# Loading x for the last sum in parts, and storing the states behind the last weight

## The chip, the cores and the metric

The kernel runs on the 8 cores of one Trainium2 chip, on two dies of four cores each. Each core has TensorE (PE: matrix products; PEld is its weight load), VectorE (DVE), ScalarE (ACT), GpSimd (POOL) and SyncE (SP), which here only issues DMA transfers, all on one queue and in program order. The metric is the device time of one execution in microseconds, which is that of the slowest core. It was measured over three runs of the kernel before.

## What is computed

One layer of a hybrid streaming encoder is applied to a prompt of 2048 tokens (the first chunks of a new stream) and to 64 tokens of a running stream, with 1024 channels. Cut to what matters:

```python
h = rmsnorm(x, norm_w)
q, k, v, z_a, xbc, z_b, dt_raw, g_a, g_b = jnp.split(h @ w_in, ...)
attn = swa_prompt(q, k, v, ...)                   # window of 128 tokens, with sinks
xbc = causal_conv(xpad, conv_w, conv_b)           # -> xs, bm, cm
y, h_last = ssd_scan(xs, dt, a, bm, cm, h0)       # recurrent state per head
y = rmsnorm((y + d_skip * xs) * jax.nn.silu(z_b)) # in two groups
o_a = (attn * jax.nn.silu(z_a)) @ w_o_attn
o_b = y @ w_o_ssd
merged = jax.nn.sigmoid(g_a) * o_a + jax.nn.sigmoid(g_b) * o_b
x = x + merged @ w_out                            # the last sum
return x, new_k, new_v, new_conv, h_last
```

The last line but one is the sum that the change's title speaks of, and `h_last` (for the prompt and for the running stream) are the states.

## The kernel before

Each core owns 256 tokens of the prompt and 8 of the running stream (`DENSE` = 264 columns) and makes the recurrent state that reaches its tokens itself: the tokens ahead of its own (`PREV` = 1792 columns) are worked through in four passes, with the convolution and the state sums, for which only some of the weights are used. Channels lie on partitions, tokens in columns. x comes from `x_t`, which is stored with channels as rows; a row of 264 columns is 1056 bytes.

All products with weights go by tiles of 128 output channels, one of `STREAM`'s entries each: `("ob", 3, 0)` is tile 3 of the product with `w_o_ssd`. The order is v, k, q, zb, then the four passes (B and x tiles, in pass 1 also C), then za, ga with oa, gb, ob, and out. A tile is 1024 x 128 weights of 512 KB. For accuracy each weight and each input is split into a high and a low part, and a tile takes three products for each of 8 blocks of 128 channels, 24 in all (`project`, lines 1681 to 1683).

A weight goes through four hands. SP loads it (`load_w`, line 503) into one of `SLOTS` = 4 buffers, as soon as the tile four places earlier has been projected (the wait of line 501). ScalarE makes the high part (`high_w`, line 743), VectorE (for some tiles GpSimd) the low part (`low_w`, line 1175), and TensorE projects. ScalarE and VectorE have an order written out by hand, in which the work on weights stands between the work on the tiles' results. The results of the projections lie in PSUM banks, three of them in turn in this stage, and a bank has to be emptied before it is written again.

SP's order is written out by hand too, and is what the change touches. After the first loads it goes through `STREAM` from its fifth entry on: it issues the weight and behind some of them other transfers. Behind weight `("ob", 0, 0)` it stores the two states (lines 550 and 551, 512 KB each) when the last `s_state` is there. Behind weight `("ob", 2, 0)` it loads x for the last sum (line 555, 1056 KB, one transfer of 8 tiles), when the last `s_y` is there, since the buffer `y_out` holds other data of the scan until then. Behind the last weight come the eight stores of `y_t` (line 559), each behind VectorE's sum of its tile.

The last sum is `residual` (line 1513): VectorE takes the bank of tile `out f`, multiplies by 0.5, adds x from `y_out[:, f, :]` and writes to the same place. For f = 0 it waits for x. The tiles out 0 and out 1 are projected first up to their last block and then completed, so that both end at the same time.

Three buffers that the change uses are free at some time: `row_tile` (1024 columns) holds rows of x for their squares, all ten of them in pass 1 (line 747, counted by `rows_squared`); `column_sums` and `mean_sq` (516 columns each) hold what is needed to scale x for a pass, and the scaling of pass 4 is done within pass 3 (line 1212, counted by `scaled`). GpSimd's queue loads x for passes 3 and 4 and the inputs of the scan (1024 KB twice and smaller ones) between the passes.

Of the kernel before, what the change touches and what calls it, by code (L numbers as in the profile page):

```python
# [19 lines left out]
ALU = mybir.AluOpType  # L20
# [4 lines left out]
P = 128  # L25
D = 1024
KT = D // P
# [18 lines left out]
DENSE = OWN + MINE  # L46
# [3 lines left out]
PASSES = len(PASS_TILES)  # L50
# [6 lines left out]
HALO = CHUNK  # L57
# [10 lines left out]
for _p in range(2, PASSES + 1):  # L68
# [34 lines left out]
STREAM = (  # L103
    [("v", 0, 0), ("v", 1, 0), ("k", 0, 0), ("k", 1, 0)] + [("q", f, 0) for f in range(KT)]
    + [("zb", f, 0) for f in range(KT)])
# [25 lines left out]
XO = XCOLS - HO  # L131
BLOCKS = [("o", 0, HO - 2 * P, XO), ("o", HO - 2 * P, P, XO + HO - 2 * P), ("o", HO - P, P, XO + HO - P)]
OB = len(BLOCKS)
PASS_BLOCKS = {}
for _p in PASS_TILES:
# [7 lines left out]
ROW_ORDER = ([TILE_OF[2] + m for m in range(PASS_TILES[2])] + [TILE_OF[2] - 1]  # L143
             + [TILE_OF[3] + m for m in range(PASS_TILES[3] - 1)] + [TILE_OF[3] - 1]
             + [TILE_OF[4] + m for m in range(PASS_TILES[4] - 1)])
# [40 lines left out]
SEG_AT, EVAC_AT = {}, []  # L186
# [44 lines left out]
def build_program():  # L231
    nc = bass.Bass("TRN2", target_bir_lowering=False)

    def dram(name, shape, kind):
        return nc.dram_tensor(name, shape, FP32, kind=kind).ap()

    x_t = dram("x_t", [D, XCOLS], "ExternalInput")
# [20 lines left out]
    state_prompt = dram("state_prompt", [NSTATE, D], "ExternalOutput")  # L258
    state_sample = dram("state_sample", [NSTATE, D], "ExternalOutput")
# [6 lines left out]
    def sb(name, shape, dt=FP32):  # L266
        return es.enter_context(nc.sbuf_tensor(name, shape, dt))
# [7 lines left out]
    def sem(name):  # L275
        return es.enter_context(nc.semaphore(name))
# [15 lines left out]
    state = sb("state", [P, D])  # L292
    column_sums, mean_sq = sb("column_sums", [P, 2, BLOCK_COLS]), sb("mean_sq", [P, 2, BLOCK_COLS])
    spread = column_sums[:, :, :].rearrange("p i n -> p (i n)")
    row_tile, row_stats = sb("row_tile", [P, D]), sb("row_stats", [P, 4, len(ROW_ORDER)])
# [20 lines left out]
    def words(at, *shape, rows=P, of=shared):  # L316
        n = int(np.prod(shape))
        v = of[0:rows, at:at + n]
        if len(shape) == 1:
            return v  # L320
        names = "abcd"[:len(shape)]
        return v.rearrange(f"p ({' '.join(names)}) -> p {' '.join(names)}", **dict(zip(names, shape)))
# [53 lines left out]
    state_s = words(a.take(D), D, of=hp_f)  # L376
# [12 lines left out]

    merged_hi, merged_lo, merged_raw = at_hi[:, :, :], at_lo[:, :, :], at_raw  # L390
    y_out = words(2 * DENSE, KT, DENSE)

    ident, tri = consts[:, C_IDENT:C_IDENT + P], consts[:, C_TRI:C_TRI + P]
    head_mean, all_mean = consts[:, C_HEAD:C_HEAD + P], consts[:, C_MEAN:C_MEAN + P]
# [22 lines left out]
    S = {n: sem(n) for n in names}  # L417
# [4 lines left out]
    M = {n: sem("d_" + n) for n in dma_names}  # L422

    def proj_to(t):

        return SEG_AT[t] + len(PIECES[t])
# [4 lines left out]
    def bank_of(s):  # L431
        return banks[:, BANK_AT[s], :]
# [4 lines left out]
    def worked(buffer, c, n, lo):  # L437

        return wholes[buffer][lo][:, :, c:c + n]
# [55 lines left out]
    with es, nc.Block() as block:  # L495
        @block.sync
        def _(sp):
            def load_w(i):

                if i >= SLOTS:  # L500
                    sp.wait_ge(S["proj_done"], used_at[i - SLOTS])
                kind, n, _ = STREAM[i]
                sp.dma_start(w_raw[:, i % SLOTS, :, :].rearrange("p k n -> p (k n)"), w_tiles[FIRST_TILE[kind] + n])\
                    .then_inc(w_in[i % SLOTS], 16)

            def load_x(b):
                buffer, c, n, at = BLOCKS[b]
                sp.dma_start(worked(buffer, c, n, 0),
                             x_t[:, at:at + n].rearrange("(k p) n -> p k n", p=P)).then_inc(x_in[b], 16)

            load_x(0)
            sp.dma_start(consts[:, :], consts_in).then_inc(M["consts_in"], 16)
            sp.dma_start(params[:, :], params_in).then_inc(M["params_in"], 16)
            load_w(0)
            load_w(1)
            load_x(1)
            load_x(2)
            load_w(2)
            sp.dma_start(onehot, onehot_in).then_inc(M["rel_in"], 16)
            sp.dma_start(rel_table, rel_table_in).then_inc(M["rel_in"], 16)  # L520
            load_w(3)
            for b in PASS_BLOCKS[1]:
                load_x(b)
            for i in range(SLOTS, len(STREAM)):
                load_w(i)
                for b, t in zip(PASS_BLOCKS[2], (("zb", 4, 0), ("zb", 6, 0))):
                    if STREAM[i] == t:
                        load_x(b)
                if STREAM[i] == ("q", 7, 0):

                    sp.wait_ge(S["dve_emptied"], 2)
                    for g in range(NKV):
                        here, there = (slice(0, HEAD), slice(HEAD, P)) if g % 2 == 0 else (slice(HEAD, P), slice(0, HEAD))
                        sp.dma_start(k_n[there, g, :], k_n[here, g, :]).then_inc(M["k_doubles"], 16)
                if STREAM[i] == ("zb", 3, 0):
                    sp.wait_ge(M["k_doubles"], 16 * NKV)
                    sp.dma_start(k_prompt, k_n[0:HEAD, :, HALO + OWN - P:HALO + OWN]).then_inc(M["kv_out"], 16)
                    sp.dma_start(k_sample, k_n[0:HEAD, :, HO - SAMPLE:HO]).then_inc(M["kv_out"], 16)
                    sp.dma_start(v_prompt, v_win[:, UNITS - 2, :]).then_inc(M["kv_out"], 16)
                    sp.dma_start(v_sample, v_win[SAMPLE:P, UNITS - 1, :]).then_inc(M["kv_out"], 16)  # L540
                if STREAM[i] == ("x", 2, 2):
                    sp.wait_ge(S["tails_kept"], len(TAILED))
                    sp.dma_start(conv_tails, tails[:, :, :].rearrange("p c i -> p (c i)")).then_inc(M["conv_out"], 16)
                if STREAM[i] == ("x", 4, 2):

                    sp.wait_ge(S["acs_rows_kept"], 1)
                    sp.dma_start(acs_dram, acs_rows[:, :]).then_inc(M["acs_out"], 16)
                if STREAM[i] == ("ob", 0, 0):
                    sp.wait_ge(S["s_state"], 2 * 3)
                    sp.dma_start(state_prompt, state[:, :]).then_inc(M["state_out"], 16)  # L550
                    sp.dma_start(state_sample, state_s).then_inc(M["state_out"], 16)
                if STREAM[i] == ("ob", 2, 0):

                    sp.wait_ge(S["s_y"], 2 * 3)
                    sp.dma_start(y_out, x_t[:, XO + HALO:XO + HALO + DENSE].rearrange("(k p) n -> p k n", p=P))\
                        .then_inc(M["x_res_in"], 16)
            for f in range(KT):
                sp.wait_ge(S["dve_emptied"], EVAC_AT[SEG_AT["out", f, 0]][1])
                sp.dma_start(y_t[f * P:(f + 1) * P, :], y_out[:, f, :]).then_inc(M["y_out"], 16)
            sp.wait_ge(M["kv_out"], 16 * 4)  # L560
            sp.wait_ge(M["kept_out"], 16 * 2)
            sp.wait_ge(M["conv_out"], 16)
            sp.wait_ge(M["state_out"], 32)
            sp.wait_ge(M["y_out"], 16 * KT)

        @block.gpsimd
        def _(pool):
# [23 lines left out]
            def load_ssd_rows():  # L591

                pool.wait_ge(S["proj_done"], used_at[AT["x", KT - 1, PASSES - 1]])
                pool.wait_ge(M["acs_out"], 16)
                for u in range(OT + 1):
                    _, cols, _, c = unit(u)
                    pool.dma_start(acs_b[:, :, c:c + cols], acs_dram[:, c:c + cols].partition_broadcast(P))\
                        .then_inc(M[f"acs_in{u}"], 16)
                pool.dma_start(state_s, state_in).then_inc(M["state_s_in"], 16)
# [561 lines left out]
        def _(dve):  # L1161
# [346 lines left out]
            def residual(f):  # L1508
                t = ("out", f, 0)
                dve.wait_ge(S["proj_done"], proj_to(t))  # L1510
                if f == 0:
                    dve.wait_ge(M["x_res_in"], 16)
                dve.scalar_tensor_tensor(y_out[:, f, :], bank_of(SEG_AT[t])[:, 0:DENSE], 0.5, y_out[:, f, :], ALU.mult, ALU.add)\  # L1513
                    .then_inc(S["dve_emptied"], 1)
                dve.wait_ge(S["dve_emptied"], EVAC_AT[SEG_AT[t]][1])

# [4 lines left out]
            for at, n, factor in ((A_NORM, KT, -0.5), (A_QW, 1, -0.5 * HEAD ** -0.5), (A_KW, 1, -0.5), (A_SSDN, KT, -0.5)):  # L1521
                v = params[:, at:at + n]
# [55 lines left out]
            for i, t in enumerate(CONV_ORDER):  # L1578
                p, j = t[2], PASS_STEP[t]
# [76 lines left out]
            for f in range(KT):  # L1656
                low_w(AT["out", f, 0] + AHEAD)
                residual(f)
# [517 lines left out]
```

## Time and profile before

| | us |
|---|---|
| median of 3 runs | 651.15 (650.49 to 652.11) |
| the profiled execution | 650.3 |
| its span, slowest core (core 2) | 648.4 |
| spans of the eight cores | 636.5 to 648.4 |

On core 2, over its span of 648.4 us:

| engine | busy us | share |
|---|---|---|
| TensorE | 604.9 | 93% |
| its weight load | 579.3 | 89% |
| VectorE | 438.9 | 68% |
| ScalarE | 354.1 | 55% |
| GpSimd | 73.3 | 11% |

The span runs from a core's first to its last instruction; each core's times count from its own start. Busy time is what an engine's instructions took; issuing a transfer doesn't count as busy. The granted clock is TensorE's, as a share of its full speed. "a <- b" reads as "a waited for b", or for an instruction "output <- inputs". A chain of waits follows the work that ended last back from the end, at each step to what released it. The landing of a transfer is the time from its issue until its data is there. The profile calls the buffer of the weights `w_lo_f`, and `y_out` and other buffers cut from one large one `shared`; `hp_f` is another that holds several.

### The profile page before, as it was taken

To read this page: it belongs to the slowest core of one execution; us is meant where nothing else is said; L and a number is where in the kernel's file an instruction comes from. 1 tells how busy PE (TensorE), PEld (TensorE's weight loads), DVE (VectorE), ACT (ScalarE), POOL (GpSimd) and SP (SyncE) were. 2 spreads that over 40 slices of the span, in tenths; PEclk is the share of its full clock that TensorE was granted. 3 is DMA by queue.
4 is the path that set the end of the run, shared out by engine and by line. 5 is a ranking of instruction groups with operands and counts; after the bars stand their busy time and mean duration, and the time that the engine had idled before them with its cause. 6 is when DMAs were issued, how large, how long until landed. Compare 5 with 4: busy or idle time off the path is not lost.

```text
span 648.4 us, 13144 instructions; the slowest of 8 cores (636.5 to 648.4 us)
## 1 busy us (share of the span) xinstructions
PE 604.9 (93%) x4508; PEld 579.3 (89%) x4508; DVE 438.9 (68%) x777; ACT 354.1 (55%) x643; POOL 73.3 (11%) x115
## 2 busy tenths in 40 slices
PE   5998998899999999898999999899998989998797
PEld 4997998789999998788999999899996989998797
DVE  4769889605755856679667885867789783665654
ACT  3558658825566543676356644474494443463431
POOL 0130015411310004000100002000020110000000
PEclk9899999989999999989999999899997999999799
DMA  7644574223232316223252224632341524449353
GB/s 222 197 136 128 158 211 129 77 66 100 98 130 88 109 61 201 86 81 98 70 161 66 86 79 109 189 98 99 131 144 53 163 97 132 130 138 268 119 169 126
DMA packets 30944, 81.07 MB, mean 125 GB/s; under 512 B 3232, under 2 KB 13344, under 8 KB 30880
## 3 DMA queue, kind: packets, MB, share of 16 engines
q1 hardware_dynamic: 27248, 67.60, 33.3%
q0 software_dynamic: 3632, 12.64, 7.4%
q8 instruction: 37, 0.61, 0.4%
q14 instruction: 27, 0.22, 0.1%
HBM read 77.23 MB, written 2.73 MB: 123 GB/s over the span
## 4 chain that ended last, share of the span: by engine, by line
PE 63%; DVE 14%; issue 8%; ACT 8%; DMA 6%; DVEq 1%; SPq 0%; ACTq 0%; POOL 0%; POOLq 0%
PE banks L1681 16%; PE banks L1682 15%; PE banks L1683 15%; DMA w_lo_f<-w_tiles 4%; DVE shared L1348 3%; PE banks L1870 3%; DVE w_lo L1175 3%; PE banks L1857 2%; ACT w_hi L743 2%; DVE hp_f L1212 2%; DMA ho_hi_f<-x_t 2%; PE banks L1813 1%; PE banks L1814 1%; ACT shared L805 1%; PE banks L1692 1%
## 5 line engine op out<-in xcount | busy, mean ns | idle before, releaser
L1681 PE MATMUL banks<-hp,w_hi 128*128 128x258 f32 (+2 forms) x544 | 168.3, 309 | 5.9 <-DVE w_lo L1175 5.9
L1682 PE MATMUL banks<-hp,w_hi 128*128 128x258 f32 (+2 forms) x544 | 164.9, 303 | 0.0
L1683 PE MATMUL banks<-hp,w_lo 128*128 128x258 f32 (+2 forms) x544 | 164.6, 303 | 0.0
L1348 DVE SCALAR_TENSOR_TENSOR shared<-shared,params_sb 128x385 f32<-128x385 f32 (+3 forms) x126 | 96.0, 762 | 100.6 <-POOL shared L575 55.5
L743 ACT ACTIVATE w_hi<-w_lo_f 128x1024 fp32r<-128x1024 f32 x110 | 115.5, 1051 | 83.8 <-DMA w_lo_f<-w_tiles 78.5
L1175 DVE TENSOR_TENSOR w_lo<-w_lo_f,w_hi 128x1024 fp32r<-128x1024 f32 x103 | 127.0, 1234 | 48.4 <-ACT w_hi L743 47.3
L1681 PE MATMUL banks<-ho_hi,w_hi 128*128 128x264 f32 (+3 forms) x432 | 130.6, 302 | 2.3 <-DVE shared L1244 1.0
L1682 PE MATMUL banks<-ho_lo,w_hi 128*128 128x264 f32 (+3 forms) x432 | 126.2, 292 | 0.0
L1683 PE MATMUL banks<-ho_hi,w_lo 128*128 128x264 f32 (+3 forms) x432 | 126.1, 292 | 0.0
L1681 PEld LDWEIGHTS banks<-hp,w_hi 128*128 128x128 f32 x544 | 104.5, 192 | 6.8 <-issue 6.6
L1682 PEld LDWEIGHTS banks<-hp,w_hi 128*128 128x128 f32 x544 | 104.3, 192 | 0.0
L1683 PEld LDWEIGHTS banks<-hp,w_lo 128*128 128x128 f32 x544 | 104.2, 192 | 0.0
L1681 PEld LDWEIGHTS banks<-ho_hi,w_hi 128*128 128x128 f32 x432 | 81.4, 188 | 6.0 <-issue 5.4
L1682 PEld LDWEIGHTS banks<-ho_lo,w_hi 128*128 128x128 f32 x432 | 81.4, 189 | 0.7 <-issue 0.5
L1683 PEld LDWEIGHTS banks<-ho_hi,w_lo 128*128 128x128 f32 x432 | 81.1, 188 | 0.0
L840 ACT ACTIVATE shared<-banks 128x258 f32<-128x258 f32 (+3 forms) x72 | 29.8, 418 | 58.2 <-PE banks L1683 58.2
L854 ACT ACTIVATE shared<-shared,params_sb 128x385 f32<-128x385 f32 (+3 forms) x42 | 34.6, 823 | 8.4 <-ACT shared L840 7.2
L1681 PE MATMUL banks<-at_hi,w_hi 128*128 128x264 f32 x128 | 37.9, 296 | 1.1 <-DVE shared L1513 1.1
L866 ACT ACTIVATE shared<-shared 128x512 f32<-128x512 f32 (+1 forms) x40 | 22.9, 572 | 27.2 <-DVE shared L1348 27.1
L1682 PE MATMUL banks<-at_lo,w_hi 128*128 128x264 f32 x128 | 36.8, 288 | 0.0
L1683 PE MATMUL banks<-at_hi,w_lo 128*128 128x264 f32 x128 | 36.7, 287 | 0.0
L1870 PE MATMUL banks<-shared 128*128 128x128 f32 x224 | 31.4, 282 | 0.0
(245 smaller groups left out, 893.1 us busy)
## 6 DMA issues: line engine op xcount, KB each, us to landing
w_lo_f<-w_tiles SPq DMA_DIRECT2D x110, 512.0 KB, 3.6
row_tile<-x_rows POOLq DMA_DIRECT2D x10, 512.0 KB, 3.9
hp_f<-x_t SPq DMA_DIRECT2D x2, 1032.0 KB, 12.8
hp_f<-x_t POOLq DMA_DIRECT2D x2, 1032.0 KB, 12.0
hp_f<-acs_dram POOLq DMA_DIRECT2D x2, 1024.0 KB, 13.7
hp_f<-x_t SPq DMA_DIRECT2D x2, 776.0 KB, 8.6
hp_f<-x_t POOLq DMA_DIRECT2D x2, 776.0 KB, 10.3
shared<-x_t SPq DMA_DIRECT2D x1, 1056.0 KB, 14.1
```

Source lines behind the costliest of these rows:

```text
L743: act.activation(w_hi[:, i % SLOTS, :, :], w_raw[:, i % SLOTS, :, :], ACT.Copy).then_inc(S["w_hi_ready"], 1)
L840: act.activation(pre[:, slot, at:at + n], bank_of(s)[:, 0:n], ACT.Copy).then_inc(S["act_emptied"], 1)
L854: act.activation(acc[:, i % 3, H0:at], pre[:, slot, H0:at], ACT.Identity, bias=conv_wb[:, c, TAPS:TAPS + 1], scale=conv_wb[:, c, H0:TAPS]) ...
L866: last = act.activation(acc[:, i % 3, LEAD:PASS_COLS[p]], acc[:, i % 3, LEAD:PASS_COLS[p]], ACT.Silu)
L1175: dve.tensor_tensor(w_lo[:, i % SLOTS, :, :], w_raw[:, i % SLOTS, :, :], w_hi[:, i % SLOTS, :, :].bitcast(FP32), ALU.subtract).then_inc(S[ ...
L1212: last = dve.scalar_tensor_tensor(h[:, k, :], x[:, k, :], params[:, A_NORM + k:A_NORM + k + 1], mean_place(b)[1], ALU.mult, ALU.mult)
L1348: ins = dve.scalar_tensor_tensor(acc[:, i % 3, H0:n], pre[:, slot, j:n - H0 + j], conv_wb[:, c, j:j + 1], acc[:, i % 3, H0:n], ALU.mult, A ...
L1681: pe.matmul(out, w_hi[:, w, k, :], hi[:, k, :], start=k == 0, stop=False)
L1682: pe.matmul(out, w_hi[:, w, k, :], lo[:, k, :], start=False, stop=False)
L1683: mm = pe.matmul(out, w_lo[:, w, k, :], hi[:, k, :], start=False, stop=k == KT - 1)
L1857: mm = pe.transpose(banks[:, 3, m * P:(m + 1) * P], acc[:, slot, LEAD + m * P:LEAD + (m + 1) * P], ident)
L1870: mm = pe.matmul(banks[:, 5 + i % 2, 0:P], b_tok[:, p % 2, m, g * P:(g + 1) * P], xw[:, i % 2, m, :], start=m == 0, stop=m == PASS_TILES[p ...
```

## The change

Instead of one transfer for all eight tiles of x there are eight, one for each tile, all counted by the same semaphore. The tiles 0 to 2 go to `row_tile` (three times 264 columns), issued behind weight x 6 of pass 2 when all rows have been squared. The tiles 3 and 4 go to `column_sums` and `mean_sq`, behind weight x 4 of pass 4 when the last block has been scaled. The tiles 5 to 7 go to their places in `y_out`, behind weight ob 2, under the wait that stood there before. VectorE's sum takes x from `x_res[f]` and writes to `y_out` as before; at f = 0 it waits for all eight. The stores of the two states, with their wait, go from behind weight ob 0 to behind the last weight, ahead of the stores of `y_t`.

```diff
--- before.py
+++ after.py
@@ -389,6 +389,10 @@
 
     merged_hi, merged_lo, merged_raw = at_hi[:, :, :], at_lo[:, :, :], at_raw
     y_out = words(2 * DENSE, KT, DENSE)
+    RES_ROW = D // DENSE
+    x_res = [row_tile[:, f * DENSE:(f + 1) * DENSE] for f in range(RES_ROW)]
+    x_res += [v[:, :, :].rearrange("p i n -> p (i n)")[:, 0:DENSE] for v in (column_sums, mean_sq)]
+    x_res += [y_out[:, f, :] for f in range(RES_ROW + 2, KT)]
 
     ident, tri = consts[:, C_IDENT:C_IDENT + P], consts[:, C_TRI:C_TRI + P]
     head_mean, all_mean = consts[:, C_HEAD:C_HEAD + P], consts[:, C_MEAN:C_MEAN + P]
@@ -507,6 +511,10 @@
                 buffer, c, n, at = BLOCKS[b]
                 sp.dma_start(worked(buffer, c, n, 0),
                              x_t[:, at:at + n].rearrange("(k p) n -> p k n", p=P)).then_inc(x_in[b], 16)
+
+            def load_residual(f):
+
+                sp.dma_start(x_res[f], x_t[f * P:(f + 1) * P, XO + HALO:XO + HALO + DENSE]).then_inc(M["x_res_in"], 16)
 
             load_x(0)
             sp.dma_start(consts[:, :], consts_in).then_inc(M["consts_in"], 16)
@@ -545,15 +553,22 @@
 
                     sp.wait_ge(S["acs_rows_kept"], 1)
                     sp.dma_start(acs_dram, acs_rows[:, :]).then_inc(M["acs_out"], 16)
-                if STREAM[i] == ("ob", 0, 0):
-                    sp.wait_ge(S["s_state"], 2 * 3)
-                    sp.dma_start(state_prompt, state[:, :]).then_inc(M["state_out"], 16)
-                    sp.dma_start(state_sample, state_s).then_inc(M["state_out"], 16)
+                if STREAM[i] == ("x", 6, 2):
+                    sp.wait_ge(S["rows_squared"], len(ROW_ORDER))
+                    for f in range(RES_ROW):
+                        load_residual(f)
+                if STREAM[i] == ("x", 4, PASSES):
+                    sp.wait_ge(S["scaled"], PASS_BLOCKS[PASSES][-1] + 1)
+                    for f in range(RES_ROW, RES_ROW + 2):
+                        load_residual(f)
                 if STREAM[i] == ("ob", 2, 0):
 
                     sp.wait_ge(S["s_y"], 2 * 3)
-                    sp.dma_start(y_out, x_t[:, XO + HALO:XO + HALO + DENSE].rearrange("(k p) n -> p k n", p=P))\
-                        .then_inc(M["x_res_in"], 16)
+                    for f in range(RES_ROW + 2, KT):
+                        load_residual(f)
+            sp.wait_ge(S["s_state"], 2 * 3)
+            sp.dma_start(state_prompt, state[:, :]).then_inc(M["state_out"], 16)
+            sp.dma_start(state_sample, state_s).then_inc(M["state_out"], 16)
             for f in range(KT):
                 sp.wait_ge(S["dve_emptied"], EVAC_AT[SEG_AT["out", f, 0]][1])
                 sp.dma_start(y_t[f * P:(f + 1) * P, :], y_out[:, f, :]).then_inc(M["y_out"], 16)
@@ -1509,8 +1524,8 @@
                 t = ("out", f, 0)
                 dve.wait_ge(S["proj_done"], proj_to(t))
                 if f == 0:
-                    dve.wait_ge(M["x_res_in"], 16)
-                dve.scalar_tensor_tensor(y_out[:, f, :], bank_of(SEG_AT[t])[:, 0:DENSE], 0.5, y_out[:, f, :], ALU.mult, ALU.add)\
+                    dve.wait_ge(M["x_res_in"], 16 * KT)
+                dve.scalar_tensor_tensor(y_out[:, f, :], bank_of(SEG_AT[t])[:, 0:DENSE], 0.5, x_res[f], ALU.mult, ALU.add)\
                     .then_inc(S["dve_emptied"], 1)
                 dve.wait_ge(S["dve_emptied"], EVAC_AT[SEG_AT[t]][1])
```

## Rows read from the trace of the kernel before

**Rows 1.** Cores: span and mean granted clock of TensorE.

```profile
core 0: 643.8 us, clock 0.979
...
core 2: 648.4 us, clock 0.976
core 3: 646.0 us, clock 0.982
...
core 7: 648.1 us, clock 0.979
```

**Rows 2.** TensorE's waits on core 2, 590 to 648 us: total, times, longest.

```profile
PE banks L1681 <- DVE w_lo L1175: 5.6, 2, 4.7
PE banks L1681 <- DVE shared L1513: 1.1, 1, 1.1
```

**Rows 3.** Chain of waits on core 2: start, us, what.

```profile
589.64 11.64 DMA w_lo_f<-w_tiles
...
601.43 1.06 ACT w_hi L743
...
602.59 1.24 DVE w_lo L1175
...
604.07 0.56 PE banks L1681
...
626.72 4.19 DMA w_lo_f<-w_tiles
```

**Rows 4.** DMA issues on core 2: queue, count, KB each, us to landing.

```profile
w_lo_f<-w_tiles SPq DMA_DIRECT2D x110, 512.0 KB, 3.6
...
y_t<-shared SPq DMA_DIRECT2D x8, 132.0 KB, 1.7
...
state_sample<-hp_f SPq DMA_DIRECT2D x1, 512.0 KB, 7.9
```

**Rows 5.** Time line of SP on core 2: start, us, issue.

```profile
580.18 0.39 SPq L550 DMA_DIRECT2D state_prompt<-state  x1
...
585.99 0.39 SPq L555 DMA_DIRECT2D shared<-x_t  x1
...
629.98 3.23 SPq L503 DMA_DIRECT2D w_lo_f<-w_tiles  x2
633.30 13.41 SPq L559 DMA_DIRECT2D y_t<-shared  x8
```

**Rows 6.** DMA issues, the load of x: core 2, then core 1.

```profile
shared<-x_t SPq DMA_DIRECT2D x1, 1056.0 KB, 14.1
...
shared<-x_t SPq DMA_DIRECT2D x1, 1056.0 KB, 8.0
```

**Rows 7.** Time line of SP, weights from ob on: cores 0, 2, 3, 7.

```profile
593.78 17.83 SPq L503 DMA_DIRECT2D w_lo_f<-w_tiles  x7
...
599.44 10.56 SPq L503 DMA_DIRECT2D w_lo_f<-w_tiles  x2
...
600.23 8.09 SPq L503 DMA_DIRECT2D w_lo_f<-w_tiles  x2
...
601.40 8.04 SPq L503 DMA_DIRECT2D w_lo_f<-w_tiles  x2
```

**Rows 8.** Windows, busy per engine, clock, DMA, GB/s: core 2, then core 0.

```profile
604.10:609.70 5.60, 5.60 (x27) 5.60 (x28) 4.22 (x8) 2.74 (x4) 0.00 (x0) 0.53 0.01 2
...
589.10:593.80 4.70, 4.68 (x26) 4.70 (x27) 4.51 (x10) 2.03 (x3) 0.00 (x0) 0.64 0.92 301
```

**Rows 9.** Core 2 by line: row squares, scaling, weights between 290 and 312 us.

```profile
L747 ACT ACTIVATE row_tile<-row_tile x10: 1043/1062/1066, 137.3 to 225.7; 128x1024 f32<-128x1024 f32 x10
...
L1212 DVE SCALAR_TENSOR_TENSOR hp_f<-hp_f,params_sb,mean_sq x64: 412/448/2590, 50.1 to 371.6; 128x258 f32<-128x258 f32 x32, 128x194 f32<-128x194 f32 x32
...
L503 SPq DMA_DIRECT2D w_lo_f<-w_tiles x4: 328/328/328, 292.8 to 310.9; - x4
...
DMA to landing us min/median/max: 3.3/3.5/3.6
```

## The prediction

> **What bounds the kernel now.** I read first the list of cores: core 2 is the slowest with 648.4 us, core 7 follows with 648.1 us, core 0 needs 643.8 us [rows 1]. The time is that of the slowest core, so every term below is worked out for core 2 and then for the cores that would be slowest after it. The profiled execution took 650.3 us with a span of 648.4 us, so 1.9 us lie around the span; the median of the three runs shown is 651.15 us, 0.85 us above this execution. I carry the sum out on the execution and add 0.85 us at the end.
>
> Second, who TensorE waits for in the last stage. On core 2 between 590 and 648 us it stands for only two things: the low part of a weight (the 4.7 us wait; 0.9 us more of this group lies at the first tile of W_oB, behind VectorE's own row of y_low subtractions) and once 1.1 us for VectorE to empty a bank [rows 2]. The 4.7 us are the only large hole, and the question is what ended last there.
>
> Third, the chain of waits over that hole. The weight of tile ob 3 is issued at 589.64 us and lands 11.64 us later, at 601.28 us; then ScalarE makes the high part (1.06 us), VectorE the low part (1.24 us), and TensorE starts the tile at 604.07 us, 2.79 us after the landing [rows 3]. A weight lands in 3.6 us in the median of 110 [rows 4], so this one is 8.0 us late. What stood ahead of it is in the time line of SP: two stores of the states, 512 KB each, from 580.18 us on, and the whole x of 1056 KB, issued at 585.99 us [rows 5]. The x load lands 14.1 us after its issue, at 600.1 us [rows 6], and the weight that was issued behind it on the same queue lands 1.2 us after that. So the weight waited for x, and x for what was still moving before it.
>
> Fourth, what the hole costs. SP issues a weight when the tile four places earlier is projected, so the distance of two issues is the time of a tile. Core 0, which has no such hole, issues seven of them in 17.83 us including the last one's 0.33 us: (17.83 - 0.33) / 6 = 2.92 us a tile. On core 2 the weights of ob 6 and ob 7 lie 10.56 - 0.33 = 10.23 us apart, so tile ob 3 costs 7.3 us too much; by the same sum on core 7 8.04 - 0.33 - 2.92 = 4.8 us, and on core 3 4.8 us [rows 7]. It is more than the wait, as the granted clock of TensorE falls behind it: from 604.10 to 609.70 us it is 0.53, nearly all of it at the lower level (1.2 GHz), with TensorE idle for 4.7 us ahead of it [rows 2, 8]. Of the 7.3 us, 4.7 are hole and 2.6 are slow clock.
>
> **The change part by part.** *The whole x load goes from the place behind weight ob 2; three of its eight tiles stay there.* 3 x 132 = 396 KB instead of 1056 KB. SP's issue time grows: one issue takes 0.39 us [rows 5], three take 1.2 us, done by 587.2 us, and the weight behind them is held for tile gb 7 until 589.64 us anyway. The nearest rows for the landing of 1056 KB here are 8.0 us on core 1 and 14.1 us on core 2 [rows 6]; by bytes, three eighths of these are 3.0 and 5.3 us, so the parts land between 589.0 and 591.3 us. No part can take longer than the whole did: if the count of loads and not the bytes set the time, it is the old 14.1 us, which is the bound on the other side. I take the upper one of the two by bytes, since core 2 is the contended one. Weight ob 3, issued at 589.64 us, then lands by its own 3.6 us at 593.2 us, or 1.2 us behind the parts at 592.5 us; 593.2 us it is. Plus 2.79 us TensorE could start at 596.0 us. It is free for ob 3 at 604.07 - 4.70 = 599.4 us. Margin 3.4 us, so the hole goes, and with it the cause of the slow clock.
>
> A 132 KB transfer of the same queue is in the trace: the stores of y_t, 1.7 us to landing in the median [rows 4]. Against this edit speaks a rule of the Trainium skill, page "DMA: Bandwidth & Descriptors", section "Rules for kernel authors": many small transfers should be gathered into one large one, because each carries a fixed part; the same page's fit for transfers of the GpSimd queue is 2.0 us plus the bytes by 436 GB/s. As an estimate from that page three parts end to end would take 3 x 2.3 = 6.9 us and weight ob 3 would start at about 599 us, with nearly no margin; the 1.7 us of the y_t stores lie below the page's 2.3 us, and I go by them.
>
> *Five tiles are loaded during the passes*, three behind weight x 6 of pass 2 into the buffer of the row squares, two behind weight x 4 of pass 4 into those of the column sums and means. Added to SP are five issues of about 0.39 us and two waits. What stands behind a waiting SP is every later weight, and TensorE for them, so the waits matter: the last square of a row is at 225.7 us and the last scaling of a pass at 371.6 us [rows 9]. Weight x 6 of pass 2 is one of the four issued between 292.8 and 310.9 us, a new weight about every 6 us, each landing in 3.3 to 3.6 us [rows 9]; pass 4 starts only behind pass 3, whose scalings those at 371.6 us were. Both waits are over when SP comes to them, so they cost nothing. The three tiles take at most the 5.3 us of above, and the queue has some 2.4 us free after each weight, so at worst one weight is some 3 us late; it is loaded three tiles, some 18 us, ahead of its use. I take nothing, between 0 and 1 us, for both places. If that cover were gone, what a weight is late would go straight to TensorE.
>
> *The stores of the states move behind the last weight.* 1024 KB leave the queue ahead of weights ob 1 to ob 3, which only helps, and two issues of 0.39 us leave SP. At the new place they are passed by nothing that TensorE waits for: on their own core the last weight is already issued. Behind them on SP stand the eight stores of y_t. The last weight is issued at 629.98 + 3.23 - 0.33 = 632.9 us, the last store of y_t at 633.30 + 13.41 - 0.33 = 646.4 us, behind VectorE's last sum: that is 13.5 us [rows 5] for two stores of which the second landed 7.9 us after its issue at the old place [rows 4]. The longest landing in this stage was that of x, 14.1 us for about as many bytes [rows 6]. So the end is as before, the last store 1.7 us behind its issue [rows 4]; price 0, at most 14.1 + 0.8 - 13.5 = 1.4 us.
>
> *VectorE's last sum* reads x from another buffer: the same instruction and shape. Its one wait now counts eight loads; the last lands before 600 us and is asked for after 626 us. No price.
>
> **Sum.** Core 2: 648.4 - 7.3 = 641.1 us. Core 7: 648.1 - 4.8 = 643.3. Core 3: 646.0 - 4.8 = 641.2. Core 0 has no such hole and stays at 643.8 us [rows 1, 7]; it lost its time earlier (its clock from 589.10 to 593.80 us is 0.64 [rows 8], behind a gap that the change doesn't touch). So the slowest core is now core 0, and the gain is 648.4 - 643.8 = 4.6 us, not the 7.3 us of the slowest core. Time of this execution 643.8 + 1.9 = 645.7 us; on the median **651.15 - 4.6 = 646.5 us**. What is late next: the 1.1 us for VectorE's bank at tile out 4, behind a weight that is issued only when out 0 is complete (626.72 us, landing 4.19 us later) [rows 2, 3]. That stays.
>
> **The rivals.** *(a) Half of the lateness stays.* Three parts between two weights might be slower than their bytes, and the spread of 8.0 to 14.1 us for the same load on two cores says that what the other cores move counts too [rows 6]. If x still takes 11 us, it lands at 597.0 us, weight ob 3 at 598.2 us and TensorE starts at 601.0 us: 1.6 us of hole, and a clock loss as on core 0 (a tile of 4.70 us with its clock at 0.64 [rows 8], 1.8 us too long). Core 2 then ends at 648.4 - 7.3 + 3.4 = 644.5 us, the time is 644.5 + 1.9 + 0.85 = 647.2 us. Against it: 660 KB less of x and 1024 KB less of states on every core.
>
> *(b) The change doesn't do what it says.* If the lateness comes from all cores moving their weights at once and not from what is queued ahead, nothing moves: 651 us. For it: core 1's x load was quick with the same things ahead of it. Against: a weight that has nothing of this kind ahead lands in 3.6 us in the same trace, with all cores at work [rows 4].
>
> *(c) Slower: the states at the end meet the out weights of another core.* The cores end at different times, 643.8 and 648.4 us for two of them [rows 1], so the stores of an early core move while a later one waits for the weight of out 4, which has no slack: TensorE already stands 1.1 us for it [rows 2]. Each us that it lands after 4.19 us is one us more, and a hole of 4.7 us cost 2.6 us of clock besides. The gain of 4.6 us is used up when this weight lands 2.0 us later with the clock loss, at 6.2 us; with 9 us it is 646.5 + 4.8 + 2.6 = 654 us. Against it: the stores at their old place were beside weights too, and the weights that a core issues ahead of its own stores don't stand behind them.
>
> *(d) Core 0's early clock loss (1.8 us) doesn't come in another execution.* Then core 7 is slowest with 643.3 us, and the time 646.0 us; it belongs to the forecast's own spread. The runs of before spread over 1.6 us.
>
> **How the numbers follow.** The forecast with (d) 0.75, (a) 0.10, (b) 0.08, (c) 0.07. The predicted time is the forecast's, 646.5 us. Its own spread, 1.6 us of the runs plus up to 1.4 us for the end and 1 us for the passes on the upper side, is 645 to 648.5 us; (a) lies inside. For 8 in 10 I need all but (b) and (c), which hold 0.15, and room for tails: 644.5 to 649.5 us. A measurement of this kernel tells about 0.3% from no change, 2.0 us: faster means below 649.2 us. The forecast and (a) give 0.85, of which 0.03 falls within the bound: faster 0.82. Same: 0.03 and (b), 0.11. Slower: (c), 0.07.
>
> **What would show it.** Right: on every core the weight of ob 3 lands in under 6 us, the wait of TensorE for the low part has no entry over 1.5 us in the last stage, the clock is 1.00 over the W_oB tiles, two neighbouring weight issues there are 2.92 us apart everywhere, and the slowest core is one that had no hole before. Wrong in the mechanism: ob 3 lands as late as before with three loads ahead of it. Wrong in the covers: SP waits at the new waits of pass 2 or 4, or a weight there lands after 6 us and TensorE stands for it. Wrong at the end: a store of y_t that lands more than 2 us after the last sum, or a wait of more than 2 us at out 4. And if core 0's kind of early loss hits more cores, the time is up to 2 us above the forecast with every step right.

## The result and the profile after

The changed kernel takes 647.05 us in the median of 13 runs (645.18 to 650.52), the kernel before 651.77 us beside it: ratio 0.993, 95% interval 0.9911 to 0.995. The gain is 4.7 us, and 0.7% is more than the 0.3% that a measurement tells from no change: faster, by about what was forecast (4.6 us, to 646.5 us). Here and below medians are over all runs, while the ratios leave out the runs in which one die was longer at a lower granted clock (here one of the kernel before, at 678.41 us). The profiled execution took 645.75 us, 1.85 us more than its span.

The page of after and the list of cores (span, clock), as [rows 1]:

```profile
span 643.9 us, 13153 instructions; the slowest of 8 cores (636.0 to 643.9 us)
...
core 0: 641.9 us, clock 0.984
...
core 2: 636.8 us, clock 0.992
core 3: 643.9 us, clock 0.976
...
core 7: 643.8 us, clock 0.981
```

Core 3 is the slowest. What TensorE waits for there from 575 to 645 us (total, times, longest), as [rows 2]:

```profile
PE banks L1696 <- ACT hp_f L924: 1.0, 1, 1.0
PE banks L1696 <- DVE w_lo L1190: 0.8, 1, 0.8
PE banks L1696 <- DVE shared L1528: 0.6, 1, 0.6
```

The hole of 4.7 us is gone. What is left are three gaps of at most 1.0 us: before tile gb 7 (ScalarE), at the first tile of W_oB, and at out 4. The windows of the same core (us, busy time per engine, granted clock, DMA share, GB/s), as [rows 8]:

```profile
589.00:596.00 7.00, 5.42 (x43) 5.26 (x44) 6.64 (x12) 3.33 (x6) 0.00 (x0) 1.00 0.66 208
596.00:628.00 32.00, 32.00 (x267) 32.00 (x266) 20.96 (x35) 13.22 (x18) 0.00 (x0) 1.00 0.56 173
```

For 32 us TensorE is busy without a break and its clock is 1.00, the upper level (2.4 GHz), where core 2 had 0.53 for 5.6 us behind its hole [rows 8]. SP's time line (start, us, issue), as [rows 5, 7]:

```profile
589.29 1.67 SPq L517 DMA_DIRECT2D shared<-x_t  x3
592.99 21.69 SPq L507 DMA_DIRECT2D w_lo_f<-w_tiles  x8
...
629.27 0.38 SPq L570 DMA_DIRECT2D state_prompt<-state  x1
...
630.22 11.99 SPq L574 DMA_DIRECT2D y_t<-shared  x8
```

Eight weights in 21.69 us are (21.69 - 0.33 - 0.8) / 7 = 2.94 us a tile, with the 0.8 us gap of W_oB's first tile taken out; 2.92 us was the figure without a hole. From SP's first issue of x to the end it takes 643.9 - 589.29 = 54.6 us; on core 2 before it was 648.4 - 585.99 = 62.4 us [rows 1, 5]. Core 3's DMA issues (count, KB each, median us to landing), as [rows 4, 6]:

```profile
w_lo_f<-w_tiles SPq DMA_DIRECT2D x110, 512.0 KB, 3.6
...
y_t<-shared SPq DMA_DIRECT2D x8, 132.0 KB, 2.8
...
state_sample<-hp_f SPq DMA_DIRECT2D x1, 512.0 KB, 6.0
...
row_tile<-x_t SPq DMA_DIRECT2D x3, 132.0 KB, 3.5
shared<-x_t SPq DMA_DIRECT2D x3, 132.0 KB, 3.9
...
column_sums<-x_t SPq DMA_DIRECT2D x1, 132.0 KB, 5.2
```

Each of the three parts lands in 3.6 to 4.2 us on the eight cores (medians of three), where the whole x took 8.0 and 14.1 us on two of them [rows 6]. From the first issue to the last landing the three take 4.8 to 5.7 us. So the change does what its diff says. It has two halves, though: fewer bytes of x behind ob 2, and no states ahead of them. The runs take them apart.

### The profile page after: what moved, and what is told of

It is laid out like the page before. It is cut to its first block, busy times and chain, and to the rows that moved or that the text cites. A ratio compares the mean times of both kernels' runs of the same rounds, so it can differ in the third digit from the quotient of the medians.

```text
span 643.9 us, 13153 instructions; the slowest of 8 cores (636.0 to 643.9 us)
## 1 busy us (share of the span) xinstructions
PE 605.9 (94%) x4508; PEld 579.1 (90%) x4508; DVE 439.3 (68%) x777; ACT 353.9 (55%) x643; POOL 73.3 (11%) x115
## 4 chain that ended last, share of the span: by engine, by line
PE 63%; DVE 16%; issue 8%; ACT 8%; DMA 3%; DVEq 1%; ACTq 0%; POOL 0%; SPq 0%; POOLq 0%
PE banks L1696 16%; PE banks L1697 16%; PE banks L1698 16%; DVE shared L1363 3%; DVE w_lo L1190 3%; PE banks L1885 3%; DMA w_lo_f<-w_tiles 2%; PE banks L1872 2%; DVE hp_f L1227 2%; PE banks L1828 1%; ACT w_hi L758 1%; PE banks L1829 1%; ACT shared L820 1%; DMA ho_hi_f<-x_t 1%; PE banks L1975 1%
## 5 line engine op out<-in xcount | busy, mean ns | idle before, releaser
L1696 PEld LDWEIGHTS banks<-hp,w_hi 128*128 128x128 f32 x544 | 103.3, 190 | 1.9 <-issue 1.7
L1697 PEld LDWEIGHTS banks<-hp,w_hi 128*128 128x128 f32 x544 | 103.2, 190 | 0.0
```

What stands on the lines that cost most here:

```text
L1696: pe.matmul(out, w_hi[:, w, k, :], hi[:, k, :], start=k == 0, stop=False)
L1697: pe.matmul(out, w_hi[:, w, k, :], lo[:, k, :], start=False, stop=False)
```

## The experiments

The diffs are cut to the lines that matter. The theory: x between the weights makes ob 3 late, and three eighths of its bytes there don't. The rivals: the states ahead of it are the cause; the count of transfers, not the bytes; all cores' traffic, whatever is queued.

**Each half alone.** The first kernel, e1, is the one before with the states moved behind the last weight, and x left whole behind ob 2; the second, e2, is the changed one with the states put back behind ob 0. The edit of e1 (e2 is the same the other way round):

```diff
-                if STREAM[i] == ("ob", 0, 0):
-                    sp.wait_ge(S["s_state"], 2 * 3)
-                    sp.dma_start(state_prompt, state[:, :]).then_inc(M["state_out"], 16)
-                    sp.dma_start(state_sample, state_s).then_inc(M["state_out"], 16)
...
+            sp.wait_ge(S["s_state"], 2 * 3)
+            sp.dma_start(state_prompt, state[:, :]).then_inc(M["state_out"], 16)
+            sp.dma_start(state_sample, state_s).then_inc(M["state_out"], 16)
```

> Only the two state stores move behind the last weight; x stays one load of 1056 KB behind weight ob 2. My theory is that the weight of ob 3 is late by all that is queued ahead of it, x most of all: ob 2's weight now lands some 2 us earlier, x needs about 8.7 us behind it, so x lands near 10 to 12 us after its issue and ob 3's weight 9 to 10 us after its own; a hole of 2 to 3 us stays on most cores and the time is 648.5 to 650 us, about half of the gain. Rival 'the states are the cause': no hole, 647 us. Rival 'x alone': hole of 3 to 5 us as before, 651 to 652 us.

> Only x is loaded in parts, five of eight tiles in the passes; the states are stored behind weight ob 0 as before. My theory: ob 2's weight lands 5.5 to 6 us after its issue as before, the three parts some 3.5 us behind it, ob 3's weight 6 to 7 us after its issue, which TensorE does not notice (it has some 9.8 us until it needs the tile, less 2.8 us for the two engines between): no hole at ob 3, 647 us like the whole change. Rival 'the states are the cause': ob 3's weight still lands after 9 us or more, hole of 3 us or more, 650 to 652 us.

Measured: e1 647.09 us, ratio 0.9913 (0.9881 to 0.9944); e2 647.3 us, 0.9915 (0.988 to 0.9949). Either half alone gives the whole gain, as far as intervals of some 2 us to either side can tell. Core 3 of e1, TensorE's waits from 585 to 648 us, and its load of x:

```profile
PE banks L1680 <- DVE w_lo L1174: 1.9, 2, 1.1
```

```profile
shared<-x_t SPq DMA_DIRECT2D x1, 1056.0 KB, 10.1
```

Without the states the whole x lands in 6.8 to 10.6 us on the eight cores, and the hole at ob 3 is 1.1 us here (1.3 us on one other core, none on six). In the kernel before it landed in 12.1 to 14.1 us on six cores, which had holes of 2.6 to 4.7 us, and in 8.0 and 8.1 us on the two that had none. Behind the 1.1 us the clock stays at 1.00 (602.8 to 606.0 us), so this hole costs only itself. In e2, with the states in their old place, the three parts land in 4.3 to 5.7 us (medians) and no core has a hole at ob 3. The largest wait for a low part is this one of core 4, and its 1.4 us lie at gb 7:

```profile
PE banks L1697 <- DVE w_lo L1191: 2.2, 2, 1.4
```

So at this place it takes both, some 2 MB between ob 0 and ob 3, to make the hole of before. Neither x alone nor the states alone does it here.

**The count of transfers.** e1, with x as eight loads of 132 KB at the same place.

```diff
-                    sp.dma_start(y_out, x_t[:, XO + HALO:XO + HALO + DENSE].rearrange("(k p) n -> p k n", p=P))\
-                        .then_inc(M["x_res_in"], 16)
+                    for f in range(KT):
+                        load_residual(f)
```

> As e1 (states behind the last weight, all of x behind weight ob 2), but x in eight loads of 132 KB instead of one of 1056 KB. My theory, that bytes count: the last part lands when the single load of e1 lands, within 1 us, and the time is that of e1, 648.5 to 650 us. Rival 'each load has its own cost': the last part lands 3 us or more later than in e1, and the hole at ob 3 is longer by as much, 651 to 653 us. Rival from the other side: eight loads let the weight through sooner, hole shorter than in e1.

Measured: 646.66 us, 0.9911 (0.9877 to 0.9945), as e1 with one load. The traces of the two are less alike than their times. SP issues the eight in 3.7 to 5.0 us instead of 0.39 us; on core 0:

```profile
589.58 3.71 SPq L515 DMA_DIRECT2D shared<-x_t  x8
```

The weight of ob 3 goes out behind them, 4.2 to 5.5 us after that of ob 2 (3.8 to 4.2 us in e1). The last part lands 9.5 to 10.7 us after the first issue on the eight cores, 10.1 us in the median, against 6.8 to 10.6 us and 7.3 us for the one load of e1. TensorE stands at ob 3 on all eight cores, for 0.2 to 1.4 us, in e1 on two. So the number of loads has a price too, here mostly SP's issue time. It is small enough for this place, and the time shows no difference.

The rule of the Trainium skill weighed in the prediction (page "DMA: Bandwidth & Descriptors", section "Rules for kernel authors": gather small transfers) would have made eight parts the slower ones. The trace agrees in the landing (10.1 against 7.3 us), and in the time no difference shows.

**What is left of x.** The changed kernel without the eight `load_residual(f)` at their three places; the last sum adds what lies in the buffers, so its y is not that of the layer.

```diff
-                    dve.wait_ge(M["x_res_in"], 16 * KT)
-                dve.scalar_tensor_tensor(y_out[:, f, :], bank_of(SEG_AT[t])[:, 0:DENSE], 0.5, x_res[f], ALU.mult, ALU.add)\
+                    dve.wait_ge(S["s_y"], 2 * 3)
+                dve.scalar_tensor_tensor(y_out[:, f, :], bank_of(SEG_AT[t])[:, 0:DENSE], 0.5, x_res[f % 5], ALU.mult, ALU.add)\
```

> The changed kernel without any load of x for the last sum (the sum then adds what lies in three of the buffers, so y is not the reference's): what all eight loads still cost. My theory is that both the five in the passes and the three behind weight ob 2 are fully hidden: 647 us, within 0.3% of the changed kernel (645 to 648.5), and the gaps of TensorE at gb 7, ob 0 and out 4 (0.7 to 1.8 us each) are still there. Rival 'the remaining loads cost': 1 to 2 us less than the changed kernel, 645 us, with the gaps at gb 7 or ob 0 shorter.

Measured: 647.08 us, 0.9909 (0.9875 to 0.9944). The eight loads cost nothing that can be measured, those in the passes included, so the loads of x hold nothing more that shows.

**The rival that ends slower.** The states are put where a weight has no slack: behind the weight of out 3, ahead of that of out 4.

```diff
+                if STREAM[i] == ("out", 3, 0):
+                    sp.wait_ge(S["s_state"], 2 * 3)
+                    sp.dma_start(state_prompt, state[:, :]).then_inc(M["state_out"], 16)
+                    sp.dma_start(state_sample, state_s).then_inc(M["state_out"], 16)
```

> The changed kernel, but the two state stores go behind the weight of out 3, ahead of that of out 4, which TensorE waits for already (0.4 to 1.8 us). It asks what the place behind the last weight is worth. My theory: weights behind the stores landed in 5.5 to 7.5 us at the old place (ob 1), so out 4's weight lands 2 to 4 us later than its 3.4 to 4.4 us, TensorE's wait at out 4 grows from about 1 us to 3 to 5 us, with a slow clock behind it: 650 to 653 us. Rival 'stores take nothing from a load behind them': 647 us, wait at out 4 as in the changed kernel.

Measured: 650.83 us, 0.9982 (0.9958 to 1.0005): the gain is gone. The chain of waits (start, us, what) and TensorE's wait on core 3:

```profile
620.21 7.32 DMA w_lo_f<-w_tiles
...
627.67 1.06 ACT w_hi L759
...
629.97 0.44 DVE shared L1529
```

```profile
PE banks L1697 <- DVE shared L1529: 4.2, 1, 4.2
```

The weight lands after 7.32 us; on core 3 of the changed kernel it lands after 3.70 us. It is 3.6 us later, and the wait is 4.2 us instead of 0.6 us, 3.6 us longer. That is the price that rival (c) put on it, one us for one us, and the loss of clock that it added is there too: 0.50, the lower level (1.2 GHz), from 630.5 to 634.0 us, behind the wait. The wait names VectorE's bank, yet what ended last is the weight: its low part stands in VectorE's order ahead of the sum that empties that bank. At out 4 the eight cores wait 1.5 to 4.2 us (0.4 to 1.8 us in the changed kernel).

**More bytes, no states.** e1, and behind the whole x five of its tiles once more, into `row_tile` (three), `column_sums` and `mean_sq`.

```diff
+                    for f, to in enumerate(x_more):
+                        sp.dma_start(to, x_t[f * P:(f + 1) * P, XO + HALO:XO + HALO + DENSE]).then_inc(M["x_res_in"], 16)
```

> States behind the last weight as in e1, which had no hole with 1056 KB of x ahead of weight ob 3; here five of the eight tiles of x are loaded once more into the free buffers at the same place, so 1716 KB of loads stand ahead of ob 3, and no store. Theory 'it is the bytes on the queue ahead, loads or stores alike': x and its repeats land 4 to 6 us later than x in e1, ob 3's weight 9 to 12 us after its issue, the hole of 2 to 5 us is back on most cores, 650 to 653 us. Rival 'it was the stores of the states': no hole, 647 us.

Measured: 654.0 us, 1.0023 (1.0 to 1.0047). The hole is back with loads only, 0.9 to 4.1 us on six of the eight cores, so it needs no stores. Whether the bytes or the number of loads bring it, this run doesn't part, as both rose. And on core 3 the way is another one than foreseen, as SP's time line and the wait show:

```profile
587.60 0.39 SPq L553 DMA_DIRECT2D shared<-x_t  x1
588.03 5.04 SPq L556 DMA_DIRECT2D row_tile<-x_t  x3
593.11 1.87 SPq L556 DMA_DIRECT2D column_sums<-x_t  x1
...
595.71 39.33 SPq L505 DMA_DIRECT2D w_lo_f<-w_tiles  x13
```

```profile
PE banks L1684 <- DVE w_lo L1178: 4.9, 2, 4.1
```

Three issues behind the whole x take 5.04 us, and the weight of ob 3 is issued at 595.71 us, 8.5 us behind ob 2's at 587.18 us (in e1 that distance is 3.8 us). It then lands in 6.53 us, which would have been in time for a weight issued 4 us behind ob 2's. So here SP itself was held up, and the hole is the late issue. On core 2 it is the landing: the weight goes out 4.3 us behind ob 2's, lands in 8.4 us, and the hole is 1.5 us.

**Another place.** The kernel before, with the whole x behind ob 6: 20 us behind the states.

```diff
-                if STREAM[i] == ("ob", 2, 0):
+                if STREAM[i] == ("ob", 6, 0):
```

> The kernel before with one line changed: the whole load of x goes behind weight ob 6 instead of ob 2, the states stay behind ob 0. All bytes are still in this stage, only some 12 us apart. Theory 'two bursts that meet': each alone is short enough for the 7 us that a weight may take here (9.8 us from its issue to its use, less 2.8 us for the high and low part), so no hole at ob 3 or ob 7: 647 us. Rival 'the load of x is too long wherever it stands': the hole moves to tile ob 7 with 3 us or more, 650 to 652 us.

Measured: 653.15 us, 1.001 (0.9988 to 1.0033). So the theory of two bursts that must meet falls as well. With the states alone behind ob 0, weight ob 3 lands in 3.7 to 4.8 us and no core has a hole there; the hole has moved to ob 7, with 0.5 to 5.6 us on six cores. On core 1 the chain and the wait of TensorE are those of before, at ob 7 instead of ob 3:

```profile
605.11 11.43 DMA w_lo_f<-w_tiles
...
616.67 1.06 ACT w_hi L743
```

```profile
PE banks L1681 <- DVE w_lo L1175: 6.4, 2, 5.6
```

The x load was issued at 602.63 us and took 12.7 us there. So 1056 KB of x are enough by themselves at this place. What differs is the time that the weight behind it is allowed to land in: three tiles of 2.92 us, plus the gap at W_oB's first tile if that lies between, less the 2.79 us from its landing to TensorE. At ob 7 it is 3 x 2.92 - 2.79 = 6.0 us, at ob 3 6.6 to 6.9 us. Landing less allowed stands against the hole that each trace shows:

| kernel, core | gap, us | landing | allowed | difference | hole |
|---|---|---|---|---|---|
| before, core 2 | 0.9 | 11.6 | 6.9 | 4.7 | 4.7 |
| e1, core 3 | 0.8 | 8.0 | 6.8 | 1.2 | 1.1 |
| e9, core 5 (below) | 0.8 | 9.1 | 6.8 | 2.3 | 2.1 |
| e12, core 2 (below) | 0.6 | 12.2 | 6.6 | 5.6 | 5.4 |
| e8, core 1, at ob 7 | none | 11.4 | 6.0 | 5.4 | 5.6 |
| after, core 3 | 0.8 | 3.6 | 6.8 | -3.2 | none |

On the other cores of before, e1, e8, e9 and e12 with a hole at these tiles, difference and hole agree within 0.2 us too. It holds for a weight that is issued on time, so not for core 3 of e7.

The head start of x counts too: the weight of ob 7 is issued 605.11 - 602.63 = 2.5 us behind x, that of ob 3 in e1 3.4 us, as the gap at gb 7 lies between. So the place behind ob 2 has some 1.7 us more in hand than the one behind ob 6.

**Long rows.** The kernel before, with x in a copy of its own that has 8448 bytes in a row instead of 1056.

```diff
+    x_last = dram("x_last", [P, KT * DENSE], "ExternalInput")
-                    sp.dma_start(y_out, x_t[:, XO + HALO:XO + HALO + DENSE].rearrange("(k p) n -> p k n", p=P))\
+                    sp.dma_start(words(2 * DENSE, KT * DENSE), x_last)\
```

> The kernel before with only the layout of x for the last sum changed: an extra input holds it with one row of 8448 bytes for each of 128 partitions, instead of 1024 rows of 1056 bytes. Place, order and bytes as before, states behind ob 0. Theory 'the short rows make the load slow': x lands some 3 us after ob 2's weight on every core, 8 to 9 us after its issue, ob 3's weight 6 to 7 us after its own, no hole, 647 us. Rival 'bytes and the neighbour cores': x still takes 12 to 14 us on most cores, hole of 3 us or more, 651 to 652 us.

Measured: 650.54 us, 0.9964 (0.994 to 0.9989), about half of the gain. The same bytes land in 7.0 to 11.3 us. On core 5:

```profile
shared<-x_last SPq DMA_DIRECT2D x1, 1056.0 KB, 11.3
```

So the short rows are likely a part of the lateness, and not all of it.

**The gaps that are left, and the changed kernel again.** e6 makes half of the y_high pieces after the work on gb 7, and empties the bank of out 1 ahead of the low part of out 4. e11 is e6 once more and e10 the changed kernel once more, side by side. e12 is e1 with the same two moves: whole x, no gap at gb 7.

```diff
                     if kind == "scale":
-                        for f in range(KT):
+                        for f in range(KT // 2):
+                            y_high(f)
+                    if kind == "low":
+                        for f in range(KT // 2, KT):
                             y_high(f)
...
-                low_w(AT["out", f, 0] + AHEAD)
+                if f != 1:
+                    low_w(AT["out", f, 0] + AHEAD)
                 residual(f)
+                if f == 1:
+                    low_w(AT["out", f, 0] + AHEAD)
```

> The changed kernel with two pieces of work moved in the engines' orders: ScalarE makes four of the eight high parts of y only after the high part of weight gb 7 and the gate of gb 4, and VectorE makes the last sum of tile out 1 ahead of the low part of weight out 4. What each is to do: the gap of TensorE at gb 7 (0.7 to 1.1 us) goes, that at ob 0 (0.8 us) falls to about 0.4 us, that at out 4 by 0.35 us. Theory: 1.5 us less than the changed kernel, 645.5 us, and core 0's kind of clock loss behind the gap at gb 7 comes less often. Rival: the gap only moves from gb 7 to ob 0, since VectorE's low parts of y end no earlier: 646.5 to 647 us.

> The changed kernel itself, beside the next two on the same chip: 646.5 to 647.5 us.

> The kernel of e6 once more, beside the changed kernel. In e6's trace TensorE's gaps at gb 7 and out 4 were gone and that at ob 0 was 0.4 to 1.2 us, 1.5 us less in all, but the median was that of the changed kernel. Theory: the 1.5 us are real, and the spread of the executions (642 to 650 us) hid them: 645.5 us, 1 to 1.5 us below the changed kernel here. Rival: it gains nothing, 647 us.

> The kernel of e1 (only the states move, x in one load behind ob 2) with the two moves of e6. The gaps at gb 7 and ob 0 that e6 takes away are time that ob 3's weight had in e1. Theory: the hole at ob 3 comes back by what the gaps lose, 1 to 2.5 us on the slower cores, 647 us, above e11. Rival: e1's margin holds, 645.5 us like e11, with fewer edits.

Measured: e6 647.18 us, 0.9921 (0.9892 to 0.9951); e10 647.14 us, 0.9925 (0.9897 to 0.9953); e11 646.45 us, 0.9902 (0.9869 to 0.9934); e12 650.25 us, 0.9948 (0.9922 to 0.9975). In e6 and e11 the gap at gb 7 is gone and that at the first tile of W_oB is 0.2 to 0.7 us. The one at out 4 stays, with 0.2 to 1.3 us, and is now a wait for the low part. Together some 1.5 us on a core are saved. That is 0.23%, less than can be told, and no gain is shown; nothing here beats the changed kernel for certain. With the whole x the same two moves look worse: by the ratios e12 lies 0.5% above e11, some 3 us, with intervals that just overlap. Core 2 stands for it (chain, wait, load of x):

```profile
590.43 12.18 DMA w_lo_f<-w_tiles
```

```profile
PE banks L1686 <- DVE w_lo L1177: 7.1, 3, 5.4
```

```profile
shared<-x_t SPq DMA_DIRECT2D x1, 1056.0 KB, 11.9
```

The weight now comes 590.43 - 587.95 = 2.5 us behind x instead of the 3.4 us of e1's core 3, and its allowed landing is 0.2 us shorter, so about 1 us of margin went with the gaps; what else there is of the 5.4 us is in the landing, with x itself at 11.9 us where e1's longest was 10.6 us. Why it was longer stays open, and the intervals of e1 and e12 overlap. That the parts in the passes give a reserve which states alone don't is therefore likely, not settled.

## Why the prediction was right, and where it was not

*The hole and its cause.* Right in its core: weight ob 3 waited for x on its own queue. On core 3 it now lands in 3.6 us, as predicted, and has 3.2 us in hand where 3.4 us was forecast; on the eight cores it lands in 3.3 to 4.8 us. The clock loss went with the hole (1.00 on all cores from 594 to 612 us), and no core has a wait over 0.8 us for a low part.

*The size of the parts.* From the first issue to the last landing 5.3 us was taken, and 4.8 to 5.7 us is measured. That it fits is in part luck: the value scaled the landing of before, which had the states ahead of it, and with those still there (e2) the three take 5.8 to 8.4 us. The lower bound by bytes, 3.0 us, was not reached.

*The states.* This is the step that failed: their stores leave the queue, "which only helps", and no share of the gain was given to it. e1 shows that it is worth the whole gain by itself, and e2 that the split of x is too. The total was right because one of the two would have been enough, and as far as the states go that is luck. The prediction's sum has no term for them, and half of the gain was expected of e1 before it ran; 0.9% was measured, all of it. The row was there: x took 14.1 us on core 2, issued 5.8 us behind 1 MB of states [rows 5, 6], and two stores of 512 KB landed in 7.9 us [rows 4].

*The passes.* 0 was taken, 0 to 1 us allowed; e4 has no such loads and is not faster. SP's waits on core 3 show neither of the two new ones. Beside the first three loads the weights land in 3.4 to 3.7 us (before 3.3 to 3.6 us, [rows 9]), beside the other two in 4.0 to 9.7 us (before 3.6 to 9.3 us).

*The end.* Price 0 held: the last wait, for the stores of y_t, is 1.2 us as before. Yet the stores do feel the states: their median landing is 2.7 to 3.4 us on the eight cores, not the 1.7 to 2.1 us of before. They are the early ones; the last lands in time.

*The slowest core.* The gain of 4.6 us came from the step to the next slowest core, and 4.7 us was measured. The core was not core 0 but core 3, at 643.9 us (641.2 us in the working), with core 7 at 643.8 us (643.3 us). That 4.6 and 4.7 us come so close is in part luck: the forecast took the next slowest core from one execution, and in this one another core stood in its place. What sets it lies before this stage, as SP's time line of core 2 shows beside that of core 3:

```profile
581.28 1.34 SPq L517 DMA_DIRECT2D shared<-x_t  x3
```

Core 2 issues x at 581.28 us and ends at 636.8 us, 55.5 us later; core 3 issues it 8.0 us later and needs 54.6 us from there. These early losses change from one execution to the next. The runs spread over 5.3 us, not the 1.6 us of the three that the range was built on; the median hid that.

*The rivals.* (a) no: no core has half of the hole left. (b) no, although what it pointed at is there: the same load takes 6.8 to 10.6 us on different cores of one execution (e1). (c) its price is right on a core's own queue (e5), but it doesn't happen with the states behind the last weight: the waits at out 4 are 0.4 to 1.8 us. Whether another core's stores could reach that far was not tried apart from this. (d) came in this execution: core 0's gap at gb 7 is 0.9 us instead of 1.9 us, and core 0 ends at 641.9 us.

## What to carry to other kernels

A late weight is a sum: set all that stands ahead of it on the queue against the landing that is allowed at its place (tiles ahead of its use, plus gaps, less the work on it; here 6.0 to 6.9 us). When a change takes away two things from ahead of it, price each alone too, as either may be enough. Many parts are not free either: each has its issue, and what stands behind it in the issuing engine's program waits for that (e3, e7). Where the slowest of several cores is timed, the gain is the way to the next slowest one. The split of x on top of the moved states bought no time here that can be measured.

## What the runs showed of the hardware

An issue by SP isn't always 0.39 us: behind a whole x three issues took 5.04 us (e7), and on core 0 of after, behind a weight, these three took 2.48 us:

```profile
587.19 2.48 SPq L517 DMA_DIRECT2D shared<-x_t  x3
```

The same 1056 KB landed in 6.8 to 10.6 us on the cores of one execution with nothing but weights ahead (e1), and in 7.0 to 11.3 us with rows eight times as long and the states ahead (e9). In e1 cores 0 and 4 had it in 6.9 and 7.0 us, cores 3 and 5 in 10.1 and 10.6 us. What separates them, perhaps what another core moves at that time, was not tested.
